# Hybrid decoder block on 8 cores: order of the value transposes, of one high part, of the output projection's last passes, and shorter norm chains

## The chip, the cores and the metric

One Trainium2 chip, all 8 cores, no traffic between the cores. Each core computes 128 of the 1024 output rows and gets its own causal window of the input, so that every core does the same amount of work. The metric is the time in microseconds of the slowest core.

## The reference

One layer, float32, SEQ = 1024 tokens of width 1024. What matters here, shortened:

```python
hn = rms_norm(x, norm_g); proj = hn @ w_in
# head group 1: gated DeltaNet, 6 heads of width 128, chunks of tokens
qkv = silu(causal_conv(g_q, g_k, g_v))          # taps of width 4
cq = l2_normalize(q) * 128**-0.5; ck = l2_normalize(k)
o_gdn = rms_norm(gated_delta_rule(cq, ck, cv, g_log, beta), gdn_norm_g) * silu(g_z)
# head group 2: mLSTM, 6 heads; head group 3: cross-attention, 4 heads, 256 memory tokens
h_ml  = rms_norm(mlstm(...) * sigmoid(m_o), mlstm_norm_g) * silu(m_z)
o_mem = softmax(xq @ mem_k.T * 128**-0.5) @ mem_v * silu(x_z)
mixed = concat([o_gdn, h_ml, o_mem])            # width 2048, 16 heads of 128
h_res = x + mixed @ w_out                       # (128 x 2048) @ (2048 x 1024) a core
return rms_norm(h_res, final_norm_g)
```

The scale of the query and its l2 norm are factors of a whole row, so they can be put on after the recurrence: the row's output is multiplied by one number of that row.

## The kernel before

**Products in three terms.** A float32 product is made of three reduced-precision matmuls: high x high, high x low, low x high. ScalarE writes the high parts (`split_hi` for weights, `turned_hi` for the mixed heads), VectorE writes the low parts by subtraction (`split_lo`, `lo_quarters`, `turned_lo`).

**Order by hand.** Each engine has its own instruction stream, written out in the order in which it is to run, with semaphores between the streams. An engine that waits holds everything behind it in its own stream. TensorE's stream is made of *units* of the input projection (`project`), cut in slices that fill the gaps of the DeltaNet head that is under way: `fill(h, step, cum)` puts a slice behind each step of the head. Heads are taken one after the other (h = 0 to 5): turn the values, invert a block triangular matrix (levels b4 to t6), then a serial chain over 8 chunks c with the steps r, y, s (L2202, L2208, L2221 on TensorE; L1690 `rhs`, L1697 `zed`, L1708 `state` on VectorE). In the last head the filling is not input projection but the output projection, six matmuls a step.

**Values of a head.** `values(h)` on TensorE (L1927) transposes the 8 chunks of values into two PSUM banks: half 0 (chunks 0 to 3) into bank 4, half 1 into bank 5. Bank 4 also holds the last product of head h-1 with its state (L2215) until ScalarE has copied it out (L1084, semaphore `g_cq`), so `values` waits for `g_cq` before both halves. `new_values` on ScalarE (L882) copies the halves back.

**End of a head.** ScalarE copies `og` (L1084), VectorE adds the attention part (L1724), ScalarE sums the squares (L1089). `finish_a` (VectorE, L1440) makes the mean square out of it in three one-column steps that also put on the query scale `sm11` squared; GpSimd takes the power -1/2 (`finish`, L698); `finish_b` multiplies the scale with the result (L1449) and then `og`, that number and the SiLU gate (L1451), and signals `g_done`.

**Output projection.** `out_order` lists 192 matmuls: 4 groups of 256 output columns (`OUT_PARTS` joins groups 0 and 1 to one part of 512), times 16 heads k in two rows r of 8, times 3 terms. Row r = 0 comes first, group by group. Of row r = 1 (k = 0 to 7) first k = 0 to 5 of all four groups, then k = 6 of all, then k = 7 of all. Heads enter by `turn(q)` (transposes, L2038), then `turned_hi(q)` on ScalarE (L1001), then `turned_lo(q)` on VectorE (L1435). q = 3 brings k = 4 and 5 of row 1, q = 4 brings k = 6 (the last mLSTM head), q = 5 brings k = 7 (the last DeltaNet head, which waits for its norm, `g_done`). In ScalarE's stream `turned_hi(3)` stands behind `m_first(5)`, which ends in a Sigmoid that needs a table load.

**Last steps.** For each output part: VectorE adds the residual (L1740), ScalarE sums squares (L1099). Then VectorE adds the three sums (L1748), scales and adds EPS (L1749), GpSimd takes the power (L730), VectorE and ScalarE scale one half each (L1753, L1103) of `y_gain`, which VectorE has made from `y` and the gain in two halves (L1743), and each half leaves by its own DMA.

## Time and profile before

| | us |
|---|---|
| median of 3 runs (lowest, highest) | 539.83 (539.11, 573.11) |
| the profiled execution's own time | 538.6 |
| its spans, cores 0 to 7 | 532.3, 534.9, 533.1, 536.3, 535.6, 533.2, 535.2, 532.3 |
| around the slowest span (538.6 less 536.3) | 2.3 |
| granted TensorE clock, share of full | 0.988 to 0.998 |
| TensorE busy, slowest core | 513.4 (96%) |
| VectorE busy | 393.3 (73%) |
| ScalarE busy | 318.0 (59%) |
| GpSimd busy | 34.4 (6%) |

A span runs from the first to the last instruction of one core. "Busy" is time in which the engine has at least one instruction under way. Matmuls overlap, so a matmul of 0.28 us does not cost TensorE 0.28 us; the distance between the starts of two matmuls does. In the rows below PE is TensorE's matmuls, DVE is VectorE, ACT is ScalarE, POOL is GpSimd, L12 is line 12 of the kernel before.

### The profile page before, as it was taken

Reading aid. Unit: us, or ns where it says so; the run is one execution under the profiler, and the core shown is the slowest. Engines: PE = TensorE matmul, PEld = TensorE weight load, DVE = VectorE, ACT = ScalarE, POOL = GpSimd, SP = SyncE. Lnnn points to the kernel's source line nnn. Section 1 sums busy time; section 2 is a strip of 40 time slices with the busy share of each in tenths; the row PEclk is TensorE's granted clock in tenths of the full one; section 3 lists DMA queues with packets and bytes.
Section 4 is the critical chain, followed back from the end, with each engine's and each line's share of the span. In section 5 each row is a group of like instructions: output and inputs, shape, how many; then the busy total and the mean of one; then the engine's idle time right before and its main releaser. Section 6 shows DMA issues by size and latency. Waiting matters only on the chain.

```text
span 535.6 us, 11668 instructions; the slowest of 8 cores (532.3 to 536.3 us)
## 1 busy us (share of the span) xinstructions
PE 512.4 (96%) x4772; PEld 467.8 (87%) x4772; DVE 393.0 (73%) x969; ACT 318.2 (59%) x667; POOL 34.4 (6%) x55
## 2 busy tenths in 40 slices
PE   4999999999999999999999999999999999999994
PEld 2668898889999889998899988899978999998994
DVE  2998897578276897675774869666779846787894
ACT  4978984445584528845076753278472758483832
POOL 3011100000010001000010100011000101000001
PEclk8999999999999999999999999999999999999998
DMA  8972244606004334003130133400422500373901
GB/s 189 346 262 80 80 135 126 233 1 231 6 2 158 89 95 153 2 2 89 40 131 0 33 133 92 158 4 1 158 89 72 179 0 1 99 238 93 300 4 40
DMA packets 25573, 55.44 MB, mean 104 GB/s; under 512 B 13616, under 2 KB 18480, under 8 KB 20528
## 3 DMA queue, kind: packets, MB, share of 16 engines
q1 hardware_dynamic: 25376, 54.44, 31.4%
q8 instruction: 37, 0.61, 0.5%
q10 hardware_dynamic: 144, 0.26, 0.1%
q14 instruction: 16, 0.13, 0.1%
HBM read 53.39 MB, written 1.31 MB: 102 GB/s over the span
## 4 chain that ended last, share of the span: by engine, by line
PE 66%; DVE 14%; ACT 10%; DMA 5%; issue 4%; POOL 0%; POOLq 0%; SPq 0%; DVEq 0%; ACTq 0%
PE ps L1767 29%; PE ps L1761 18%; DMA w_raw<-in_w_in 3%; DVE w_lo L1135 3%; ACT w_hi L788 2%; PE ps L2208 2%; PE ps L1782 2%; DMA w_raw<-in_w_mem_kv 2%; PE ps L2221 1%; PE ps L1923 1%; PE ps L2202 1%; PE ps L1836 1%; DVE kc L1245 1%; DVE vc L1245 1%; ACT gu_hi L778 1%
## 5 line engine op out<-in xcount | busy, mean ns | idle before, releaser
L1767 PE MATMUL ps<-w_hi,xn 128*128 128x256 f32 x1024 | 211.4, 293 | 0.3 <-ACT qraw L814 0.3
L1767 PEld LDWEIGHTS ps<-w_hi,xn 128*128 128x128 f32 x1024 | 164.6, 190 | 1.8 <-issue 0.5
L1767 PE MATMUL ps<-w_lo,xn 128*128 128x256 f32 x512 | 148.1, 289 | 0.0
L1761 PE MATMUL ps<-xn,w_hi 128*128 128x512 f32 x384 | 122.1, 398 | 0.5 <-DVE w_lo L1135 0.5
L1135 DVE TENSOR_TENSOR w_lo<-w_raw,w_hi 128x512 fp32r<-128x512 f32 x156 | 101.5, 681 | 5.5 <-ACT w_hi L788 4.1
L1767 PEld LDWEIGHTS ps<-w_lo,xn 128*128 128x128 f32 x512 | 97.4, 190 | 0.5
L1761 PEld LDWEIGHTS ps<-xn,w_hi 128*128 128x128 f32 x384 | 71.4, 189 | 16.4 <-DVE w_lo L1135 1.4
L788 ACT ACTIVATE w_hi<-w_raw 128x2048 fp32r<-128x2048 f32 x38 | 72.1, 1915 | 6.3 <-DMA w_raw<-in_w_mem_kv 3.3
L1761 PE MATMUL ps<-xn,w_lo 128*128 128x512 f32 x192 | 75.6, 394 | 0.0
L1761 PEld LDWEIGHTS ps<-xn,w_lo 128*128 128x128 f32 x192 | 36.4, 189 | 7.6
L1697 DVE TENSOR_SCALAR zed<-ps,sm 128x128 f32<-128x128 f32 x48 | 16.8, 349 | 26.0 <-PE ps L2208 25.6
L824 ACT ACTIVATE kend<-ps,wend 128x128 f32<-128x128 f32 x42 | 15.2, 362 | 29.9 <-PE ps L1767 29.8
L818 ACT ACTIVATE own<-ps,rstd_tiles 128x256 f32<-128x256 f32 x16 | 7.6, 473 | 31.7 <-PE ps L1767 31.7
L1690 DVE SCALAR_TENSOR_TENSOR rhs<-ps,tab,vc 128x128 f32<-128x128 f32 x42 | 14.6, 347 | 14.4 <-PE ps L2202 14.3
L1245 DVE SCALAR_TENSOR_TENSOR kc<-raw,first,kc 128x1024 f32<-128x1024 f32 x18 | 23.1, 1284 | 1.8 <-ACT kc L867 1.4
L1231 DVE TENSOR_TENSOR raw<-ps,r_row 128x512 f32<-128x512 f32 x24 | 16.3, 684 | 10.7 <-PE ps L1761 9.2
L1245 DVE SCALAR_TENSOR_TENSOR vc<-raw,first,vc 128x1024 f32<-128x1024 f32 x18 | 23.0, 1277 | 1.2 <-ACT vc L867 1.1
L1708 DVE SCALAR_TENSOR_TENSOR state<-state,tab,ps 128x128 f32<-128x128 f32 x36 | 12.5, 346 | 12.9 <-PE ps L2221 12.4
L2208 PE MATMUL ps<-rhs,minv_t 128*128 128x128 f32 x84 | 17.2, 285 | 1.5 <-DVE rhs L1690 1.2
L702 POOL TENSOR_TENSOR sm<-sm,minus_half 128x1 f32<-128x1 f32 x6 | 7.1, 1189 | 176.5 <-DVE sm L1418 176.5
L867 ACT ACTIVATE kc<-raw,first 128x1024 f32<-128x1024 f32 x6 | 6.9, 1152 | 18.8 <-DVE raw L1231 18.8
L986 ACT ACTIVATE mnd<-ps,tab 128x129 f32<-128x129 f32 x6 | 2.2, 371 | 26.7 <-PE ps L2007 26.7
(355 smaller groups left out, 1011.1 us busy)
## 6 DMA issues: line engine op xcount, KB each, us to landing
w_raw<-in_w_in SPq DMA_DIRECT2D x30, 1024.0 KB, 5.2
w_raw<-in_w_mem_kv SPq DMA_DIRECT2D x4, 1024.0 KB, 11.1
w_raw<-in_w_out SPq DMA_DIRECT2D x4, 1024.0 KB, 6.9
xn_raw<-in_w_out SPq DMA_DIRECT2D x4, 1024.0 KB, 9.6
x_in<-in_xt SPq DMA_DIRECT2D x7, 512.0 KB, 11.9
w_raw<-in_w_in SPq DMA_DIRECT2D x2, 512.0 KB, 11.0
mem_raw<-in_mem_t SPq DMA_DIRECT2D x1, 1024.0 KB, 11.4
mem_tok<-in_mem SPq DMA_DIRECT2D x2, 512.0 KB, 17.9
```

The lines of the kernel that those rows point to most:

```text
L788: act.activation(high_of(s)[:, :, cols], src, ACT.Copy).then_inc(w_hi_done, 1)
L824: act.activation(kend[:, part % 2, :], ps[:, bank, 0:P], ACT.Copy, scale=wend[:, n, part:part + 1])
L1135: ins = dve.tensor_tensor(low, raw_part, high_of(s)[at].bitcast(F32), ALU.subtract)
L1231: dve.tensor_tensor(raw[:, b, LEAD + half * HALF:LEAD + (half + 1) * HALF], ps[:, i % 2 if n else FIRST_BANKS[i], :], r_row[:, cols], ALU. ...
L1245: ins = dve.scalar_tensor_tensor(out=dst, in0=raw[:, b, FIRST + tap:FIRST + tap + SEQ], scalar=params[:, col:col + 1], in1=dst, op0=ALU.mu ...
L1690: dve.scalar_tensor_tensor(out=rhs[:, c % 2, :], in0=ps[:, 2, 0:P], scalar=tab[:, h, T_NE, c:c + 1], in1=vc[:, c, :], op0=ALU.mult, op1=AL ...
L1697: dve.tensor_scalar(zed[:, c % 2, :], ps[:, 3, 0:P], sm[:, late_row(h) if c < OWN else weight_row(h), c:c + 1], None, ALU.mult)\
L1708: ins = dve.scalar_tensor_tensor(out=state[:, :], in0=state[:, :], scalar=tab[:, h, T_L, c:c + 1], in1=ps[:, 6, 0:P], op0=ALU.mult, op1=AL ...
L1761: return pe.matmul(dst, (wh, wh, wl)[term][:, k, :], (xh, xl, xh)[term][:, k, :], start=(j == 0), stop=(j == UNIT - 1))
L1767: return pe.matmul(dst, (xh, xh, xl)[term][:, k, :], (wh, wl, wh)[term][:, k, :], start=(j == 0), stop=(j == UNIT - 1))
L1782: pe.matmul(ps[:, 7, 0:P + 1], kend[:, part % 2, :], vx[:, part % 2, :], start=(part == 0), stop=(part == OWN - 1)).then_inc(S["m_fed"], 1)
L2208: pe.matmul(ps[:, 3, 0:P], minv_t[:, c, :], vc[:, 0, :] if c == 0 else rhs[:, c % 2, :], start=True, stop=True).then_inc(S["g_y"], 1)
```

## The change

1. `VALUE_HALVES = (1, 0)`: TensorE transposes half 1 of the values first and waits for `g_cq` only ahead of half 0; ScalarE copies in that order.
2. `turned_hi(3)` moves on ScalarE from behind `m_first(5)` to inside it, ahead of the last Sigmoid.
3. Output row r = 1: groups 0, 1 and 2 as before in k = 0 to 5, k = 6, k = 7, but group 3 takes k = 0 to 3, then k = 4, then k = 5 to 7. So groups 0 to 2 are complete nine matmuls ahead of the end. `turn(4)` moves ahead of group 3's first matmul of this row (six matmuls sooner), `turn(5)` ahead of k = 6 of group 0 (three matmuls sooner in the list).
4. VectorE takes `turned_lo(4)` between `finish_a(5)` and `finish_b(5)`, where before it came behind both.
5. Norm of a DeltaNet head: the scale `sm11` goes into the square on ScalarE and into the gate on VectorE, in place, while GpSimd takes the power. `finish_a` has one small step and one 128x128 step in place of three small ones, `finish_b` loses one small step.
6. Final norm: 1/1024 goes into the squares, EPS is a fourth column of the sums (a memset before it), so L1749 falls away. The second half is not multiplied by the gain ahead of time (second L1743) but in one step with the norm, in place of L1753.

```diff
-                for half in range(2):                               # new_values, ScalarE
-                    act.wait_ge(S["g_vt"], 2 * h + half + 1)
+                for turned_now, half in enumerate(VALUE_HALVES):
+                    act.wait_ge(S["g_vt"], 2 * h + turned_now + 1)
...
                 if h == GH - 2:                                     # m_first, ScalarE
                     advance(min(st[0] + 1, units))
+                if h == GH - 1:
+                    turned_hi(3)
                 act.wait_ge(S["unit_out"], out_by_act(unit_of(*MO[h // 2], 0) + 1))
...
                     m_first(h, ALL_UNITS)
-                    turned_hi(3)
                     split_hi(LATE + 3)
...
-                act.activation(junk[:, :], og[:, :], ACT.Square, accum_out=sm[:, 12, 0:1]).then_inc(S["g_osq"], 1)
+                act.activation(junk[:, :], og[:, :], ACT.Square, scale=sm[:, 11, 0:1], accum_out=sm[:, 12, 0:1])\
+                    .then_inc(S["g_osq"], 1)
...
-                chain.done(dve.tensor_tensor(sm[:, 13, 0:1], sm[:, 11, 0:1], sm[:, 12, 0:1], ALU.mult))
-                chain.done(dve.tensor_tensor(sm[:, 14, 0:1], sm[:, 11, 0:1], sm[:, 13, 0:1], ALU.mult))
-                dve.tensor_scalar(sm[:, 15, 0:1], sm[:, 14, 0:1], 1.0 / P, EPS, ALU.mult, ALU.add).then_inc(S["g_oms"], 1)
+                dve.tensor_scalar(sm[:, 15, 0:1], sm[:, 12, 0:1], 1.0 / P, EPS, ALU.mult, ALU.add).then_inc(S["g_oms"], 1)
+                dve.wait_ge(S["z_silu"], h + 1)
+                chain.done(dve.tensor_scalar(own_of(O_GZ, h), own_of(O_GZ, h), sm[:, 11, 0:1], None, ALU.mult))
...
-                chain.done(dve.tensor_tensor(sm[:, 10, 0:1], sm[:, 11, 0:1], sm[:, 16, 0:1], ALU.mult))
-                dve.wait_ge(S["z_silu"], h + 1)
-                dve.scalar_tensor_tensor(out=own_of(O_GZ, h), in0=og[:, :], scalar=sm[:, 10, 0:1], in1=own_of(O_GZ, h),
+                dve.scalar_tensor_tensor(out=own_of(O_GZ, h), in0=og[:, :], scalar=sm[:, 16, 0:1], in1=own_of(O_GZ, h),
...
             finish_a(GH - 1)
+            turned_lo(4)
             finish_b(GH - 1)
             split_lo(LATE + 3)
-            turned_lo(4)
             turned_lo(5)
+            chain.done(dve.memset(sm[:, 25, len(OUT_PARTS):len(OUT_PARTS) + 1], EPS))
...
-            gained_half(0)
+            dve.tensor_tensor(y_gain[:, 0:HALF], y[:, 0:HALF], fg_row[:, 0:HALF], ALU.mult).then_inc(S["o_gain"], 1)
             dve.wait_ge(S["o_sq"], len(OUT_PARTS))
-            chain.done(dve.tensor_reduce(sm[:, 26, 0:1], sm[:, 25, 0:len(OUT_PARTS)], AX.X, ALU.add))
-            dve.tensor_scalar(sm[:, 27, 0:1], sm[:, 26, 0:1], 1.0 / D_MODEL, EPS, ALU.mult, ALU.add).then_inc(S["o_ms"], 1)
-            gained_half(1)
+            dve.tensor_reduce(sm[:, 26, 0:1], sm[:, 25, 0:len(OUT_PARTS) + 1], AX.X, ALU.add).then_inc(S["o_ms"], 1)
             dve.wait_ge(S["o_rs"], 1)
-            dve.wait_ge(S["o_gain"], 2)
-            dve.tensor_scalar(y[:, HALF:], y_gain[:, HALF:], sm[:, 28, 0:1], None, ALU.mult).then_inc(S["o_last"], 1)
+            dve.scalar_tensor_tensor(out=y[:, HALF:], in0=y[:, HALF:], scalar=sm[:, 28, 0:1], in1=fg_row[:, HALF:],
+                                     op0=ALU.mult, op1=ALU.mult).then_inc(S["o_last"], 1)
...
-                if h:                                               # values, TensorE
-                    pe.wait_ge(S["g_cq"], h)
-                for half in range(2):
+                for half in VALUE_HALVES:
                     pe.wait_ge(S["g_pair"], 2 * h + half + 1)
+                    if h and half == 0:
+                        pe.wait_ge(S["g_cq"], h)
...
-                         + [(1, i, k, term) for first, last in ((0, 6), (6, 7), (7, 8)) for i in range(GROUPS)
+                         + [(1, i, k, term) for i, first, last in
+                            ((0, 0, 6), (1, 0, 6), (2, 0, 6), (3, 0, 4), (0, 6, 7), (1, 6, 7), (2, 6, 7), (3, 4, 5),
+                             (0, 7, 8), (1, 7, 8), (2, 7, 8), (3, 5, 8))
                             for k in range(first, last) for term in range(TERMS)])
...
-            output(len(out_order) - 2 * GROUPS * TERMS - 12)
+            output(out_order.index((1, 3, 0, 0)))
             turn(4)
-            output(len(out_order) - 2 * GROUPS * TERMS + 3)
+            output(out_order.index((1, 0, 6, 0)))
             turn(5)
             output(len(out_order))
```

## Rows read from the trace of the kernel before

**Rows 1.** Spans of the cores and their granted clock.

```profile
core 3: 536.3 us, clock 0.988
```

**Rows 2.** Core 3, one stretch: length, busy time of PE, PEld, DVE, ACT, POOL (instructions).

```profile
500.00:527.00 27.00, 25.76 (x213) 24.79 (x212) 22.30 (x64) 13.07 (x22) 1.08 (x2) 1.00 0.34 105
```

**Rows 3.** Timeline, core 3, values of head 1: start, length, instruction, [idle before, releaser].

```profile
172.33 0.36 ACT L1084 ACTIVATE og<-ps,tab 128x128 f32<-128x128 f32 x1
172.79 1.07 PE L1935 MATMUL ps<-ident,vc 128*128 128x128 f32 x8 [0.38 <-issue]
```

**Rows 4.** Timeline, core 3, later waits in heads 1, 3 and 4.

```profile
180.42 0.17 DVE L1483 TENSOR_TENSOR block_step<-b_pairs,b_inv 64x14 f32<-64x14 f32 x1 [0.41 <-DMA b_pairs<-cut]
206.44 0.35 PE L1767 MATMUL ps<-w_hi,xn 128*128 128x256 f32 x1 [0.31 <-ACT qraw L814]
339.34 0.39 PE L1815 MATMUL ps<-xn,w_hi 128*128 128x264 f32 x1 [0.42 <-DVE raw L1231]
416.60 0.73 PE L2154 MATMUL ps<-xx,odd 32*32 32x16 f32 x64 [0.16 <-DVE xx L1631]
```

**Rows 5.** Timeline, last head's chain, core 3; the last row is core 4.

```profile
508.93 1.28 ACT L976 ACT_TABLE_LOAD   x1
510.44 0.61 ACT L1001 ACTIVATE mx_hi<-ps,first 128x128 fp32r<-128x128 f32 x2
511.08 0.61 DVE L1435 SCALAR_TENSOR_TENSOR mx_lo<-ps,first,mx_hi 128x128 fp32r<-128x128 f32 x2 [0.63 <-ACT mx_hi L1001]
512.00 0.49 PE L2208 MATMUL ps<-rhs,minv_t 128*128 128x128 f32 x2 [0.67 <-DVE rhs L1690]
...
510.27 0.61 DVE L1435 SCALAR_TENSOR_TENSOR mx_lo<-ps,first,mx_hi 128x128 fp32r<-128x128 f32 x2 [0.18 <-ACT mx_hi L1001]
```

**Rows 6.** Timeline, core 3: norm of the last DeltaNet head and its way in.

```profile
523.67 0.31 ACT L1089 ACTIVATE junk<-og 128x128 f32<-128x128 f32 x1 [0.90 <-DVE og L1724]
524.11 0.16 DVE L1443 TENSOR_TENSOR sm<-sm 128x1 f32<-128x1 f32 x1 [0.47 <-ACT junk L1089]
524.73 0.54 POOL L698 TENSOR_TENSOR sm<-sm,minus_half 128x1 f32<-128x1 f32 x1 [2.77 <-DVE sm L1445]
525.50 0.35 DVE L1451 SCALAR_TENSOR_TENSOR own<-og,sm,own 128x128 f32<-128x128 f32 x1
526.69 0.27 PE L2038 MATMUL ps<-ident,own 128*128 128x128 f32 x1
```

**Rows 7.** Timeline, core 3: from the output sums to the end.

```profile
528.95 1.35 DVE L1740 TENSOR_TENSOR y<-ps,x_own 128x512 f32<-128x512 f32 x3 [1.20 <-PE ps L2082]
529.67 0.63 ACT L1099 ACTIVATE own<-y 128x512 f32<-128x512 f32 x1 [2.31 <-DVE y L1740]
...
530.70 0.40 ACT L1099 ACTIVATE own<-y 128x256 f32<-128x256 f32 x1
531.22 0.16 DVE L1748 TENSOR_REDUCE sm<-sm 128x1 f32<-128x3 f32 x1 [0.20 <-ACT own L1099]
531.41 0.15 DVE L1749 TENSOR_SCALAR sm<-sm 128x1 f32<-128x1 f32 x1
531.49 0.68 DVE L1743 TENSOR_TENSOR own<-y,fg_row 128x512 f32<-128x512 f32 x1
531.65 0.92 POOL L730 TENSOR_TENSOR sm<-sm,minus_half 128x1 f32<-128x1 f32 x1 [6.38 <-DVE sm L1749]
532.60 0.72 ACT L1103 ACTIVATE y<-own,sm 128x512 f32<-128x512 f32 x1 [1.41 <-POOL sm L730]
532.60 0.48 DVE L1753 TENSOR_SCALAR y<-own,sm 128x512 f32<-128x512 f32 x1 [0.43 <-POOL sm L730]
```

**Rows 8.** Timeline, core 3: the same GpSimd power in head 1, and VectorE beside it.

```profile
205.16 1.28 DVE L1245 SCALAR_TENSOR_TENSOR vc<-raw,first,vc 128x1024 f32<-128x1024 f32 x1
205.32 1.52 POOL L702 TENSOR_TENSOR sm<-sm,minus_half 128x1 f32<-128x1 f32 x1 [29.22 <-DVE sm L1418]
```

**Rows 9.** Timeline, core 3: an activation from SBUF whose scale is a column.

```profile
353.56 0.40 ACT L778 ACTIVATE gu_hi<-upper,g_hi 128x128 fp32r<-128x128 f32 x1
```

More of the change, by code:

```diff
@@ L218 @@
 QUARTERS = 4
+VALUE_HALVES = (1, 0)
 X_BUF = [0, 1, 2, 3, 4, 5, 6, 1]
@@ L729, in _ @@
             pool.wait_ge(S["o_ms"], 1)
-            pool.tensor_tensor(sm[:, 28, 0:1], sm[:, 27, 0:1], minus_half[:, 0:1], ALU.pow).then_inc(S["o_rs"], 1)
+            pool.tensor_tensor(sm[:, 28, 0:1], sm[:, 26, 0:1], minus_half[:, 0:1], ALU.pow).then_inc(S["o_rs"], 1)
         @block.scalar
@@ L1098, in _ @@
                 cols = slice(first * WCOLS, (last + 1) * WCOLS)
-                act.activation(y_sq[:, cols], y[:, cols], ACT.Square,
+                act.activation(y_sq[:, cols], y[:, cols], ACT.Square, scale=float(D_MODEL) ** -0.5,
                                accum_out=sm[:, 25, i:i + 1]).then_inc(S["o_sq"], 1)
@@ L1720, in gdn @@
                 dve.wait_ge(S["q_rq"], h + 1)
-                dve.tensor_scalar(sm[:, 11, 0:1], sm[:, 9, 0:1], SCALE, None, ALU.mult)
+                chain.done(dve.tensor_scalar(sm[:, 11, 0:1], sm[:, 9, 0:1], SCALE, None, ALU.mult))
                 dve.wait_ge(S["g_att"], h + 1)
@@ L1740, in _ @@
                 dve.tensor_tensor(y[:, cols], src, x_own[:, cols], ALU.add).then_inc(S["o_y"], 1)
-            def gained_half(i):
-                cols = slice(i * HALF, (i + 1) * HALF)
-                dve.tensor_tensor(y_gain[:, cols], y[:, cols], fg_row[:, cols], ALU.mult).then_inc(S["o_gain"], 1)
             dve.wait_ge(S["o_y"], len(OUT_PARTS))
-            gained_half(0)
+            dve.tensor_tensor(y_gain[:, 0:HALF], y[:, 0:HALF], fg_row[:, 0:HALF], ALU.mult).then_inc(S["o_gain"], 1)
             dve.wait_ge(S["o_sq"], len(OUT_PARTS))
-            chain.done(dve.tensor_reduce(sm[:, 26, 0:1], sm[:, 25, 0:len(OUT_PARTS)], AX.X, ALU.add))
-            dve.tensor_scalar(sm[:, 27, 0:1], sm[:, 26, 0:1], 1.0 / D_MODEL, EPS, ALU.mult, ALU.add).then_inc(S["o_ms"], 1)
-            gained_half(1)
+            dve.tensor_reduce(sm[:, 26, 0:1], sm[:, 25, 0:len(OUT_PARTS) + 1], AX.X, ALU.add).then_inc(S["o_ms"], 1)
             dve.wait_ge(S["o_rs"], 1)
-            dve.wait_ge(S["o_gain"], 2)
-            dve.tensor_scalar(y[:, HALF:], y_gain[:, HALF:], sm[:, 28, 0:1], None, ALU.mult).then_inc(S["o_last"], 1)
+            dve.scalar_tensor_tensor(out=y[:, HALF:], in0=y[:, HALF:], scalar=sm[:, 28, 0:1], in1=fg_row[:, HALF:],
+                                     op0=ALU.mult, op1=ALU.mult).then_inc(S["o_last"], 1)
         @block.tensor
```

## The prediction

> **What bounds the kernel now.** I read the spans first: core 3 is the slowest with 536.3 us [rows 1], and since each core does the same work, what shortens core 3 shortens the metric until another core is the last (core 4 has 535.6, the table above). Then the busy shares in that table: TensorE is busy for 96% of the span. So a step on another engine is worth only what TensorE waits for it, except behind the last matmul. The list of what TensorE waited for has few entries between 160 and 480 us, 3.1 us in all; the largest is the 0.38 us before the value transposes, in heads 1, 3 and 4 alike (one of three stands in [rows 3]; on cores 0 and 4 I found the same three). In the last head TensorE is busy for 25.76 of 27 us [rows 2], and 0.67 us of what is missing is one wait [rows 5]. The last matmul starts at 529.26 on the timeline; from there to 536.3 the chain of waits runs through VectorE, ScalarE and GpSimd [rows 7], and each step there counts in full. So the change has three places: the values, one wait in the last head, and the tail. One matmul of 256 columns costs TensorE 25.76/213 = 0.12 us [rows 2].
>
> **Values in the other order: 3 x 0.38 = 1.14 us of waiting goes, and I keep about none of it.** In head 1 ScalarE ends its copy of `og` at 172.33 + 0.36 = 172.69 and the transposes start at 172.79 after 0.38 us of idleness [rows 3]. Four transposes take half of 8 x 0.12 us = 0.46 us, longer than the wait, so with half 1 first the wait for `g_cq` is met when half 0 comes. Half 1 needs no more than it did; half 0 now stands behind half 1's `g_pair`, which is the last of both, but VectorE made it before the chain's last step, and TensorE had passed a later step when it came here. Then who is late next? In head 1 TensorE next waits at 206.44, 0.31 us for ScalarE's copy; in head 3 at 339.34, 0.42 us for VectorE; in head 4 at 416.60, 0.16 us for VectorE [rows 4]. If TensorE comes 0.38 us sooner and the releaser does not, it waits 0.38 us longer there. The releaser is a chain that starts with `og`: VectorE adds it, cuts the blocks, they go out and back by DMA, and VectorE waits for that DMA at 180.42 [rows 4], then runs without a wait for TensorE until past the row at 206.44. `og` itself waits for ScalarE, not for the transposes. So that chain does not move with TensorE. In heads 1 and 4 (there a like DMA wait of 1.30 us stands ahead) I keep 0.
>
> **Shorter norm of heads 0 to 4.** From the first small step to GpSimd's start it is 524.73 - 524.11 = 0.62 us before; with one step in place of three, 0.62 less 2 x 0.19 (the distance of two such steps, 524.11 to 524.30 on the timeline) = 0.24 us. The scaling of the gate runs while GpSimd takes the power: its nearest row is a 128x128 step of 0.28 us (mask times column, 503.06 on the timeline), the power takes 0.54 us [rows 6], so it is hidden; uncovered it would cost 0.28 us. `finish_b` loses 0.19. VectorE saves 2 x 0.19 + 0.19 = 0.57 us a head. In heads 1 and 4 this ends in the longer wait for the DMA. In head 3 VectorE does not wait for the DMA, the blocks' return was issued at 320.04 and took 2.2 to 2.9 us in other heads, while VectorE took it up at 322.57: so at most 0.3 us of the 0.57 gets through to the wait at 339.34. Both edits together in heads 1 to 5: 0 to 0.3 us, of which I take 0.1, next to the end that two of three waits show. The wait for `z_silu` that `finish_a` now has is old: ScalarE makes that gate ahead of `og` in its own stream.
>
> **High part 3 sooner.** ScalarE loads Sigmoid's table from 508.93 for 1.28 us, and only then writes the high part at 510.44; VectorE waits 0.63 us for it, and TensorE 0.67 us for the `rhs` behind it [rows 5]. In the new order the high part starts at 508.93, is there at 509.54, and VectorE goes on at about 510.48: 0.6 us sooner, less what separates it from its earlier steps; I take 0.5, since TensorE's wait is 0.67. The Sigmoid comes 0.5 us later, its first reader 516.97: covered. Behind it on ScalarE stands the last weight split, 0.25 us later, whose reader on VectorE comes at 518.35: covered. TensorE's `turn(3)` had ended by 506.97, so ScalarE does not wait at the new place. But on core 4 VectorE waited only 0.18 us [rows 5], on the others too: there the term is 0.2. Core 3 is the slowest and counts: 0.5; bounds 0.2 and 0.67.
>
> **Tail, up to the last matmul.** Old times of core 3. `turn(4)` starts at 523.84, six matmuls sooner. The square of `og` now has its scale in a column. It took 0.31 us [rows 6]; an activation of that size from SBUF with a column took 0.40 [rows 9], so 0.09 more. (The Trainium skill, "ScalarE: Activation LUTs", section What ACT_TABLE_LOAD costs, puts each pointer operand at 93 ns; the rows agree, and it speaks against this edit, small as it is. At no charge the norm would come 0.09 us sooner.) The small step starts at 524.20, the power at 524.44 and ends at 524.98. VectorE scales the gate 524.27 to 524.55, takes low part 4 (ScalarE's high part is there at 524.54) to 524.95, and `finish_b` runs 525.01 to 525.36. Before it ended at 525.50 + 0.35 = 525.85 [rows 6]. TensorE has 12 matmuls behind `turn(4)`, 523.95 to 525.35: it meets `turn(5)` with under 0.1 us to wait. That turn then starts at 525.42 where it started at 526.69 [rows 6]; high and low part 5 are there at 526.5; 12 matmuls last until 526.93, so nothing waits, and 18 more make the last one start at 528.91 instead of 529.26. 0.35 us.
>
> **Tail, behind the last matmul.** Groups 0 and 1 are complete 12 matmuls before the end (3 before), so their sum starts near 527.90 (528.95 before [rows 7]) and is off the path. ScalarE's three squares ran 529.67 to 531.19 in one piece of 1.5 us [rows 7]; now only the last, of 0.49 us with its read-out, follows the last sum: 528.91 + 0.39 (last matmul to sum, 528.56 to 528.95) = 529.30, sum 0.41, square 529.74 to 530.23. VectorE's product with the gain, 0.69 us, starts at 529.74 too and ends at 530.43, so it and not the square holds the reduction: 530.40 for 531.22 [rows 7], 0.82 us sooner (the 0.35 included). Without L1749 the power starts 0.24 us after the reduction's start, as it did after L1749's, at 530.64; before it was 531.65. The power took 0.92 us beside the second product with the gain [rows 7] and 0.54 us where VectorE was idle [rows 6]. In head 1 it took 1.52 us and ended 0.40 us after a VectorE step of 1.28 us that had begun 0.16 us before it [rows 8]; at the end likewise, 532.57 is 0.40 us behind 531.49 + 0.68 [rows 7]. So it waits for such a step, and with nothing beside it takes 0.54: end 531.18, final steps at 531.21 for 532.60, 1.39 us sooner. VectorE's final step grows from 0.48 to 0.69 us (the length of the product with the gain), still no longer than ScalarE's 0.72 beside it [rows 7]: 0, at most 0.1. Tail: 1.4 us, bounds 0.8 and 1.5. The lower one leaves the power at 0.92 and puts the slower final step on the path.
>
> (The Trainium skill, "SBUF — State Buffer", section Who interferes with whom: a VectorE instruction with two SBUF inputs, or one in a two-port mode such as `tensor_scalar`, shuts GpSimd out until it ends, while `tensor_reduce` never does. Rows 8 agree on the first. By the second, the in-place scaling in `finish_a` would hold up the power beside it: to 524.55 + 0.40 = 524.95, which is no later than the 524.98 above. So the sum stays as it is by either.)
>
> **Sum.** 1.4 + 0.5 + 0.1 = 2.0 us. Span 536.3 - 2.0 = 534.3, plus 2.3 around it = 536.6, against 538.6. That execution lay 1.2 us under the median of the runs, 539.83, so I forecast 539.8 - 2.0 = 537.8. If core 4, with its 0.2 for the high part, sets the time, the gain is 1.7 and this is 538.1.
>
> **Rivals.**
> - *The gain of the values is kept (0.15).* The releasers of [rows 4] move along with TensorE. For it: in head 2 no such wait stands. Against: the DMA wait in the same rows. It gives 1.04 us more: 536.8.
> - *The tail gives its lower bound (0.15).* For it: `finish_b` and TensorE meet at `turn(5)` within 0.1 us, and the gain product holds the reduction. 0.8 + 0.5 + 0.1: 538.4.
> - *No change to be seen (0.08).* The runs lie 0.7 us apart without the highest; another core late at the high part can eat the rest: 539.8.
> - *Slower (0.07).* VectorE now waits for ScalarE's high part 4 ahead of `finish_b`, and behind `turn(5)` stand all the last 30 matmuls with nothing to fill in. Each microsecond by which that high part comes after 524.6 is one of TensorE idleness. It decides from 2.0 us on, at 526.6; ScalarE would have to be held by something not in the trace, where it sat idle 0.76 us before that copy. With 2.7 us: 540.5.
> - My forecast has the rest, 0.55.
>
> **Numbers.** Own range of the forecast 537.2 to 538.6. The range for 8 in 10 takes in the two faster and smaller cases and the scatter of the runs: 535.8 to 539.8. Beyond 2% (10.8 us, about what a measurement of this kernel can tell from no change) no case reaches: faster 0.01, within 0.97, slower 0.02.
>
> **What would show it.** Right: no idleness before L1935 in heads 1, 3, 4, and TensorE's wait at the row of 206.44 grown from 0.31 to about 0.69; VectorE's 0.63 before the mixed heads' low part 3 gone and TensorE's 0.67 down to 0.2; GpSimd's last power 0.54; one square behind the last sum; last matmul to final step 2.3 us for 3.34. Wrong: if the wait at 206.44 stays at 0.31, the values' gain got through; if GpSimd's power stays at 0.92, its neighbour was not the cause; if `turn(5)` has idleness of over 0.3 us, the norm is late.

## The result and the profile after

| | before | after |
|---|---|---|
| median | 539.83 us | 537.04 us (7 runs) |
| the profiled execution's own time | 538.6 | 536.76 |
| its slowest span | 536.3 (core 3) | 535.0 (core 4) |

The ratio of after to before is 0.9952, with a 95% interval of 0.9937 to 0.9967: 2.6 us faster, bounds 1.8 and 3.4. The forecast was 2.0 us. Two of the seven runs before and one of the seven after were slow ones (573, 573 and 587 us), and the ratio leaves them out. In what follows "0.54 us for 0.92" means 0.54 us now, 0.92 before or forecast.

Spans differ by more than the change: before they go from 532.3 to 536.3 us over the cores, after from 530.2 to 535.0. So I compare stretches that start and end on the same instruction: VectorE's last sum of `og` (L1724 before, L1725 after), once in each head. From one of these sums to the next is a head; behind the last one is the tail. Each number is the median of the eight cores, worked out from the timeline's starts.

| us | before | after | difference |
|---|---|---|---|
| head 1 | 69.42 | 69.06 | -0.36 |
| head 2 | 73.04 | 73.05 | 0 |
| head 3 | 74.39 | 73.91 | -0.48 |
| head 4 | 70.97 | 70.94 | 0 |
| head 5 | 61.77 | 61.53 | -0.24 |
| tail, to the final steps' start | 9.25 | 7.85 | -1.40 |
| final steps' start to the end | 3.82 | 4.02 | +0.20 |

Together 2.28 us. Ahead of the first of these sums the change touches little, but there the cores scatter most: it starts at 169.67 to 173.15 us before and at 170.21 to 173.82 us after. What the change does there these traces can't show, and the 2.28 leaves it out.

The tail of core 4 after the change, from the timeline (columns as in [rows 6] and [rows 7]; PEld is TensorE's weight load, ACTq and SPq are the issues of the output transfers by ScalarE and SyncE). Its `og` sum starts at 523.08, that of [rows 6] at 523.35 on core 3, so 0.27 us is to be taken off [rows 6] and [rows 7] to lay them beside these:

```profile
523.93 0.15 DVE L1446 TENSOR_SCALAR sm<-sm 128x1 f32<-128x1 f32 x1 [0.56 <-ACT junk L1091]
524.00 0.28 DVE L1448 TENSOR_SCALAR own<-own,sm 128x128 f32<-128x128 f32 x1
524.16 0.54 POOL L699 TENSOR_TENSOR sm<-sm,minus_half 128x1 f32<-128x1 f32 x1 [2.52 <-DVE sm L1446]
524.31 0.35 DVE L1438 SCALAR_TENSOR_TENSOR mx_lo<-ps,first,mx_hi 128x128 fp32r<-128x128 f32 x1
524.74 0.35 DVE L1452 SCALAR_TENSOR_TENSOR own<-og,sm,own 128x128 f32<-128x128 f32 x1
525.21 0.14 PEld L2034 LDWEIGHTS ps<-ident,own 128*128 128x128 f32 x1 [0.22 <-DVE own L1452]
525.24 0.30 PE L2034 MATMUL ps<-ident,own 128*128 128x128 f32 x1
...
527.80 1.02 DVE L1742 TENSOR_TENSOR y<-ps,x_own 128x512 f32<-128x512 f32 x2 [1.46 <-PE ps L2080]
528.75 0.28 PE L2080 MATMUL ps<-xn,mx_lo 128*128 128x256 f32 x1
529.06 0.42 DVE L1742 TENSOR_TENSOR y<-ps,x_own 128x256 f32<-128x256 f32 x1 [0.24 <-PE ps L2080]
529.52 0.69 DVE L1744 TENSOR_TENSOR own<-y,fg_row 128x512 f32<-128x512 f32 x1
529.55 0.40 ACT L1102 ACTIVATE own<-y 128x256 f32<-128x256 f32 x1
530.13 0.15 DVE L1746 TENSOR_REDUCE sm<-sm 128x1 f32<-128x4 f32 x1
530.36 0.54 POOL L731 TENSOR_TENSOR sm<-sm,minus_half 128x1 f32<-128x1 f32 x1 [5.65 <-DVE sm L1746]
530.93 0.72 ACT L1106 ACTIVATE y<-own,sm 128x512 f32<-128x512 f32 x1 [0.89 <-POOL sm L731]
530.93 0.75 DVE L1748 SCALAR_TENSOR_TENSOR y<-y,sm,fg_row 128x512 f32<-128x512 f32 x1 [0.66 <-POOL sm L731]
531.68 0.40 ACTq L1108 DMA_DIRECT2D out<-y  x1
531.71 0.35 SPq L651 DMA_DIRECT2D out<-y  x1
```

The reader is to see four things. The power takes 0.54 us for 0.92 [rows 7]. One square stands behind the last sum, not three. `turn(5)` comes 2.16 us behind the `og` sum for 3.34, and there is still 0.22 us of idleness before it. The two output transfers are now issued side by side, 0.75 and 0.78 us behind the final steps' start; before it was 0.52 (VectorE's half) and 0.75.

The same transfers in the list of DMA issues (last column: median us from issue to landing), core 0 before, then core 4 after:

```profile
out<-y SPq DMA_DIRECT2D x1, 256.0 KB, 2.3
out<-y ACTq DMA_DIRECT2D x1, 256.0 KB, 2.7
```

```profile
out<-y ACTq DMA_DIRECT2D x1, 256.0 KB, 2.6
out<-y SPq DMA_DIRECT2D x1, 256.0 KB, 2.9
```

And what the 16 DMA engines did meanwhile, core 4 before (window 531.78:535.78), then core 4 after (530.93:534.93). Both windows begin with the final steps; each digit is the busy share of 0.1 us, in tenths:

```profile
DMA  0000000000020388999999999795100000000000
DMA  0000000000030000499889998999993000000000
```

The two transfers share the engines and keep them nearly full: 1.6 to 1.7 us from the first packet to the end of the last (medians of the cores), before and after. What moved is the first packet, from 1.33 to 1.60 us behind the final steps' start. (The single 2 and 3 at 1.1 us are a fetch of 8 KB of instructions.)

High part 3 in the last head, core 3 after (it answers to [rows 5]). It now stands ahead of the Sigmoid's table load (L979), and neither the low part nor the `rhs` behind it waits:

```profile
508.25 0.62 ACT L1004 ACTIVATE mx_hi<-ps,first 128x128 fp32r<-128x128 f32 x2
508.89 1.28 ACT L979 ACT_TABLE_LOAD   x1
...
509.23 0.60 DVE L1438 SCALAR_TENSOR_TENSOR mx_lo<-ps,first,mx_hi 128x128 fp32r<-128x128 f32 x2
510.36 0.40 PE L2206 MATMUL ps<-rhs,minv_t 128*128 128x128 f32 x2
```

### The profile page after: what moved, and what is told of

Its sections match the earlier page's. It is cut to its first block, busy times and chain, and to the rows that moved or that the text cites. A ratio compares the mean times of both kernels' runs of the same rounds, so it can differ in the third digit from the quotient of the medians.

```text
span 535.0 us, 11659 instructions; the slowest of 8 cores (530.2 to 535.0 us)
## 1 busy us (share of the span) xinstructions
PE 513.6 (96%) x4772; PEld 468.5 (88%) x4772; DVE 391.1 (73%) x956; ACT 318.5 (60%) x667; POOL 34.1 (6%) x55
## 3 DMA queue, kind: packets, MB, share of 16 engines
HBM read 53.39 MB, written 1.31 MB: 102 GB/s over the span
## 4 chain that ended last, share of the span: by engine, by line
PE 55%; DVE 21%; ACT 10%; DMA 8%; issue 5%; POOL 0%; SPq 0%; POOLq 0%; DVEq 0%; ACTq 0%
PE ps L1763 28%; PE ps L1757 10%; DVE w_lo L1138 4%; ACT w_hi L789 3%; DMA w_raw<-in_w_in 3%; DVE kc L1248 2%; PE ps L2206 2%; DMA w_raw<-in_w_out 2%; PE ps L1778 2%; DMA w_raw<-in_w_mem_kv 1%; PE ps L2219 1%; PE ps L1832 1%; PE ps L1919 1%; DVE raw L1234 1%; PE ps L2200 1%
```

## Heads 1 and 3: what sets their length

TensorE's 0.38 us before the value transposes is gone in heads 1, 3 and 4. But its wait at the row of 206.44 [rows 4], which I had said would grow, did not; core 0 after:

```profile
206.89 0.36 PE L1763 MATMUL ps<-w_hi,xn 128*128 128x256 f32 x1 [0.30 <-ACT qraw L815]
```

That wait could not grow: TensorE and VectorE have met some 4 us ahead of it, in the inversion of the block matrix (L2173 before, L2174 in the experiment e1_values below, L2171 after), and behind that place both move together. There TensorE waits for VectorE where VectorE is late. Core 6 before, core 0 of e1_values, core 4 after:

```profile
201.80 0.69 PE L2173 MATMUL ps<-xx,minv_t 32*32 32x32 f32 x32 [0.68 <-DVE xx L1653]
202.53 0.69 PE L2174 MATMUL ps<-xx,minv_t 32*32 32x32 f32 x32 [0.50 <-DVE xx L1654]
203.52 0.69 PE L2171 MATMUL ps<-xx,minv_t 32*32 32x32 f32 x32 [0.66 <-DVE xx L1654]
```

On core 0 of the kernel before and of the changed kernel TensorE does not wait there.

The prediction stood on VectorE's wait for a DMA at 180.42 on core 3 [rows 4]. Core 0 before has the same instruction without such a wait (the `og` sums that open and close head 1, and between them the first block step):

```profile
169.90 0.29 DVE L1724 TENSOR_TENSOR og<-og,ps 128x128 f32<-128x128 f32 x1 [3.40 <-ACT og L1084]
177.04 0.15 DVE L1483 TENSOR_TENSOR block_step<-b_pairs,b_inv 64x14 f32<-64x14 f32 x1
239.31 0.29 DVE L1724 TENSOR_TENSOR og<-og,ps 128x128 f32<-128x128 f32 x1 [1.77 <-ACT og L1084]
```

Of eight cores only 1, 3 and 6 waited there before. On core 6 it was 0.93 us, and head 1 took 241.60 - 171.48 = 70.12 us for the 69.41 of core 0:

```profile
171.48 0.29 DVE L1724 TENSOR_TENSOR og<-og,ps 128x128 f32<-128x128 f32 x1 [3.40 <-ACT og L1084]
179.63 0.17 DVE L1483 TENSOR_TENSOR block_step<-b_pairs,b_inv 64x14 f32<-64x14 f32 x1 [0.93 <-DMA b_pairs<-cut]
241.60 0.29 DVE L1724 TENSOR_TENSOR og<-og,ps 128x128 f32<-128x128 f32 x1 [1.78 <-ACT og L1084]
```

So two chains run side by side through a head, and the later one sets it: VectorE's, which can be late by itself or by its DMA, and TensorE's. The next three experiments separate them.

## Experiments

e1 to e4 change the kernel before, e5 to e10 the changed kernel. Each ran beside the kernel before on its chip; "ratio" is to that kernel. All ratios lie within 2% of 1, and most differences here are under what a time can tell, so the verdicts rest on the stretches above, which repeat within 0.03 us on most cores (head 2, which no edit shortens, has a median of 73.03 to 73.05 us in all twelve kernels). "+8.37" means 8.37 us behind the last `og` sum; for transfers the text says behind what.

**e1_values: the order of the halves alone.**

```diff
+VALUE_HALVES = (1, 0)
-                if h:
-                    pe.wait_ge(S["g_cq"], h)
-                for half in range(2):
+                for half in VALUE_HALVES:
                     pe.wait_ge(S["g_pair"], 2 * h + half + 1)
+                    if h and half == 0:
+                        pe.wait_ge(S["g_cq"], h)
```

> The kernel before with the values turned half 1 first, nothing else. Measure: distance from one head's sum of og on VectorE to the next head's, median of the cores; before it is 69.40 us from head 0 to 1, 74.39 from head 2 to 3 and 61.76 from head 4 to 5. Theory A (the next wait belongs to VectorE's chain, and two edits must come together): the three waits of 0.38 us ahead of the transposes go, but head 1 gains only what VectorE itself waited for TensorE, about 0.24 us (69.16), its wait for ScalarE's copy grows from 0.31 to about 0.44, and head 3 gains nothing (74.39), its wait for VectorE grows from 0.45 to about 0.83. Theory B (the edit carries its gain by itself): head 1 gains 0.37 (69.03), head 3 0.38 (74.01), and the later waits stay as they are. Total by A 0.2 us, by B 0.8 to 1.1 us.

Measured: 539.5 us, ratio 0.9998 (0.9979 to 1.0017). Head 1 69.11 (-0.31), head 3 74.39 (0): theory A in both, but its wait of 0.44 us for ScalarE's copy in head 1 did not come, it stayed at 0.30 to 0.32. In head 3 TensorE, 0.38 us sooner, waits that much longer for VectorE's `raw`, 0.83 us for 0.45:

```profile
339.27 0.39 PE L1816 MATMUL ps<-xn,w_hi 128*128 128x264 f32 x1 [0.83 <-DVE raw L1232]
```

**e2_norm: the shorter norm of the DeltaNet heads alone** (shortened; it also makes VectorE wait for the end of its step that writes `sm11`, as the changed kernel does).

```diff
-act.activation(junk[:, :], og[:, :], ACT.Square, accum_out=sm[:, 12, 0:1])
+act.activation(junk[:, :], og[:, :], ACT.Square, scale=sm[:, 11, 0:1], accum_out=sm[:, 12, 0:1])
...
-(three one-column steps in finish_a, one in finish_b)
+dve.tensor_scalar(sm[:, 15, 0:1], sm[:, 12, 0:1], 1.0 / P, EPS, ALU.mult, ALU.add)
+dve.tensor_scalar(own_of(O_GZ, h), own_of(O_GZ, h), sm[:, 11, 0:1], None, ALU.mult)
```

> The kernel before with the shorter norm of a DeltaNet head alone, values in the old order. Theory A: in head 3 VectorE comes 0.5 us sooner to the place where TensorE waited 0.45 us for it, so head 3 gains 0.45 us (73.94) though nothing of TensorE's own was changed; in head 1 VectorE then waits 0.25 us longer for TensorE and nothing is gained (69.40). In the tail the norm ends 0.4 us sooner. Theory B (the gain of head 3 came from the transposes): head 3 gains at most 0.1 us (74.3).

Measured: 539.06 us, ratio 0.9977 (0.9959 to 0.9996). Head 1 69.4 on the least disturbed cores (0), head 3 73.91 on three cores (-0.48; the others 74.08 to 75.06, with a later first block step, 6.79 us and more behind the `og` sum for 6.62), tail -0.35: theory A. On core 5 the blocks are back in time (the first block step comes at 6.85 us for 7.14) and head 1 still takes 69.41 us. On core 0 VectorE comes 0.4 us sooner in head 1 and gets nothing, because there the DMA is late, 7.65 us behind the `og` sum:

```profile
171.69 0.29 DVE L1723 TENSOR_TENSOR og<-og,ps 128x128 f32<-128x128 f32 x1 [3.42 <-ACT og L1084]
179.34 0.17 DVE L1482 TENSOR_TENSOR block_step<-b_pairs,b_inv 64x14 f32<-64x14 f32 x1 [0.94 <-DMA b_pairs<-cut]
241.35 0.29 DVE L1723 TENSOR_TENSOR og<-og,ps 128x128 f32<-128x128 f32 x1 [1.80 <-ACT og L1084]
```

**e3_values_norm: both together.**

> Both edits of the two runs before it in one kernel. Theory A: head 1 gains 0.37 us (69.03), more than the 0.24 and 0 of the edits alone, because TensorE and VectorE come sooner by about the same; head 3 gains 0.5 us (73.90), only 0.05 more than by the norm alone. Theory B: the sum of the two runs before it in each head.

Measured: 538.16 us, ratio 0.9970 (0.9957 to 0.9983). Head 1 69.03 to 69.06 on the three least disturbed cores (median 69.47, late DMAs), head 3 73.94, tail -0.35: theory A.

With these runs the heads can be written down. Let s be the time from the `og` sum to the first block step. Head 1, from the timelines:

```
kernel, core        s      head 1    s + 61.97
e2_norm, 5          6.85   69.41     68.82
before, 0           7.14   69.41     69.11
e2_norm, 0          7.65   69.66     69.62
before, 6           8.15   70.12     70.12
e3_values_norm, 1   6.80   69.03     68.77
after, 0            6.87   69.04     68.84
e1_values, 1        7.15   69.11     69.12
after, 4            8.03   70.01     70.00
```

Head 1 is the later of s + 61.97 (VectorE's chain) and a floor of TensorE: 69.40 with the old order of the values, 69.03 with the new. The new order lowers the floor by 0.37; the norm has VectorE ready at an s of about 6.7 (where it waits, its start less its wait, as 8.03 - 1.31 on core 4 after), and s goes down from 7.14 as far as the DMA lets it (its earliest return here was at 6.8). That is why the norm alone gives nothing and the values alone give 0.31 of 0.38. Head 3 has s + 67.28 and no floor that was met, so only the norm counts (7.13 to 6.62, with 74.39 to 73.91). Head 2 is at 73.04 on nearly all cores, with s from 6.7 to 8.7: TensorE's. Head 4 is at the DMA: s is 7.6 to 9.6 in every run, with and without the change.

**e4_high: high part 3 alone.**

```diff
+                if h == GH - 1:
+                    turned_hi(3)
                 act.wait_ge(S["unit_out"], ...)
...
-                    turned_hi(3)
                     split_hi(LATE + 3)
```

> The kernel before with the high part of turn 3 written ahead of the last Sigmoid, nothing else. Expected: head 5 (61.76 us from its first to its last sum of og, median of the cores) gains 0.2 us on most cores and up to 0.5 on a core where the last weights land late; heads 1 to 4 unchanged; the tail unchanged at 9.25 us from og to the final step. Rival: the later Sigmoid or weight split takes it back and head 5 stays at 61.76.

Measured: 539.39 us, ratio 0.9997 (0.9982 to 1.0013). Head 5 61.50 for 61.77 (-0.27) on all but one core; tail and other heads unchanged. The one is core 2 with 61.90. There, as on core 3 before, ScalarE was late because weights of the output projection landed late. Core 3 before, then core 2 of e4_high with what TensorE waited for:

```profile
505.14 1.92 ACT L788 ACTIVATE w_hi<-w_raw 128x2048 fp32r<-128x2048 f32 x1 [1.62 <-DMA w_raw<-in_w_out]
506.01 1.92 ACT L788 ACTIVATE w_hi<-w_raw 128x2048 fp32r<-128x2048 f32 x1 [2.53 <-DMA w_raw<-in_w_out]
509.83 0.49 PE L2003 MATMUL ps<-mkq 128*128 128x128 f32 x2 [0.38 <-ACT mdm L972]
```

The kept traces price such a lateness in both orders. In the old one it counts in full: the high part 0.43 us late on core 3 before made head 5 62.21 us, 0.98 us late on core 2 of e1_values 62.76. In the new one about 0.9 us are free, then it counts by another way, the `mdm` that ScalarE writes ahead of the high part: 1.05 us late on core 3 after, 61.64; 1.33 on core 2 of e4_high, 61.90; 1.50 on core 6 of e9_cut_384, 62.09.

**e5_old_order: the change with the old order of the output groups**, and low part 4 behind `finish_b`.

```diff
-            ((0, 0, 6), (1, 0, 6), (2, 0, 6), (3, 0, 4), (0, 6, 7), (1, 6, 7), (2, 6, 7), (3, 4, 5), ...
+[(1, i, k, term) for first, last in ((0, 6), (6, 7), (7, 8)) for i in range(GROUPS) ...
...
-            turned_lo(4)
             finish_b(GH - 1)
             split_lo(LATE + 3)
+            turned_lo(4)
```

> The changed kernel with the groups completed in the old order, turn(4) and turn(5) at their old places, and low part 4 behind finish_b. The last norms stay as changed. Counted from VectorE's last sum of og, the changed kernel starts its final steps at +7.85 and the kernel before at +9.25. Theory A (the shorter norm gives 0.35, the single power 0.38, L1749's absence 0.2, and the rest comes from the order, because with the old order the three squares of ScalarE again stand in one piece of 1.5 us behind the last sums and hold the reduction): reduction at about +7.5, final steps at +8.35, 0.5 us later than in the changed kernel, so 537.5 us. Theory B (the order moved only idle time, the product with the gain holds the reduction in any case): final steps at +7.9, 537.1 us.

Measured: 538.9 us, ratio 0.9972 (0.9952 to 0.9991). Final steps at +8.37 (8.34 to 8.39 on the eight cores), end 4.04 behind them: theory A. Beside e3_values_norm (+8.90, no high part moved, which leaves the tail as it is by e4_high) it prices the final norm at 0.53, beside the changed kernel (+7.85) the order at 0.52.

**e6_product_beside_power: VectorE's second product with the gain back beside the power.**

```diff
+            dve.tensor_tensor(y_gain[:, HALF:], y[:, HALF:], fg_row[:, HALF:], ALU.mult)
             dve.wait_ge(S["o_rs"], 1)
-            dve.scalar_tensor_tensor(out=y[:, HALF:], in0=y[:, HALF:], scalar=sm[:, 28, 0:1], in1=fg_row[:, HALF:], ...
+            dve.tensor_scalar(y[:, HALF:], y_gain[:, HALF:], sm[:, 28, 0:1], None, ALU.mult)
```

> The changed kernel with VectorE's second product with the gain put back beside GpSimd's last power, and the final step a tensor_scalar of one input again. Theory A (GpSimd's power is held until 0.40 us after the VectorE step of two inputs beside it): power 0.92 us, final steps at +8.23 after og's last sum for +7.85, VectorE's final step 0.48 for 0.75, its DMA issued 0.25 us ahead of ScalarE's again, and from the final steps to the end of the span 3.82 us for 4.02: net 0.18 us later than the changed kernel, 537.2 us. Theory B (the power was long because of what it read or of L1749 ahead of it, not because of its neighbour): power 0.54, final steps at about +7.85, end 0.2 us sooner, 536.85 us.

Measured: 538.01 us, ratio 0.9966 (0.9945 to 0.9988). Core 4:

```profile
529.35 0.15 DVE L1746 TENSOR_REDUCE sm<-sm 128x1 f32<-128x4 f32 x1
529.42 0.68 DVE L1747 TENSOR_TENSOR own<-y,fg_row 128x512 f32<-128x512 f32 x1
529.58 0.92 POOL L731 TENSOR_TENSOR sm<-sm,minus_half 128x1 f32<-128x1 f32 x1 [5.65 <-DVE sm L1746]
530.53 0.72 ACT L1106 ACTIVATE y<-own,sm 128x512 f32<-128x512 f32 x1 [1.26 <-POOL sm L731]
530.53 0.48 DVE L1750 TENSOR_SCALAR y<-own,sm 128x512 f32<-128x512 f32 x1 [0.43 <-POOL sm L731]
531.05 0.34 SPq L651 DMA_DIRECT2D out<-y  x1
```

The power ends at 530.50, 0.40 us behind the product's end, as the prediction had read out of [rows 7, 8]. Final steps at +8.23 on half of the cores, at +8.34 on the other half, whose last matmuls have the slower pace (last section); end 3.78 behind them: theory A. Theory B's power of 0.54 us did not come, so it was the neighbour.

**e7_low_after_norm: the change with low part 4 taken behind `finish_b` and the last `split_lo`.**

> The changed kernel with low part 4 taken behind finish_b and the last low split of the weights, as before. Theory A (its place matters, because the 30 matmuls behind turn(5) need it early): finish_b still ends at +2.01 after og's last sum, low part 4 comes at about +2.7 where TensorE wants it at about +2.4, TensorE waits about 0.3 us and the final steps start at +8.15 for +7.85: 537.3 us. Theory B (VectorE waited for ScalarE's high part 4 ahead of finish_b, the slower rival in small): finish_b ends sooner than +2.01, turn(5) starts sooner than +2.16, and the final steps come at +7.75: 536.9 us.

Measured: 538.38 us, ratio 0.9966 (0.9947 to 0.9986). Final steps at +8.17 (theory A: +8.15). The cause is only partly the one named: `finish_b` ends at +2.08 for +2.01, the first matmul behind `turn(5)` is 0.14 us late for low part 4 (0.26 us behind the turn for 0.12), and the other 0.1 is the pace of the last matmuls (last section), slow here on all eight cores. Against the two cores of the changed kernel with the same pace (+7.96) the low part costs 0.21 us. Whether the edit also brought the slow pace isn't shown. The new order without the early low part gives 0.20 of e5_old_order's 0.52 us.

**e8_two_pieces: VectorE's final step and transfer in two pieces** (shortened).

```diff
+for i in range(2):
+    cols = slice(HALF + i * HALF // 2, HALF + (i + 1) * HALF // 2)
     dve.scalar_tensor_tensor(out=y[:, cols], ...) -> sp.dma_start(out[:, cols], y[:, cols])
```

> The changed kernel with VectorE's final step cut into two steps of 256 columns and its transfer into two of 128 KB, the first issued when the first step ends. Theory A (the 0.20 us that came back behind the final steps, 4.02 us for 3.82, is the later start of VectorE's transfer, 0.78 us after the final steps' start for 0.52): with the first piece issued at about +0.40 the end is again at 3.8 us behind the final steps, or better, 536.8 us. Theory B (the two transfers share the queues when both start together, or each issue costs SP 0.35 us of its own, so that the last piece starts 0.1 to 0.4 us later than the whole did): 4.0 us or more, 537.1 to 537.4 us.

Measured: 537.36 us, ratio 0.9945 (0.9924 to 0.9966). VectorE's two steps take 0.88 us for 0.75; the pieces are issued at +0.51 and +0.91, and the end stays at 4.05 behind the final steps: theory B. The DMA engines do start as early as before the change (first packet at 1.33), but the three transfers together take 1.85 us for 1.6 to 1.7, and the early start is used up. Core 4 (530.03:534.03):

```profile
DMA  0000000000000679989998999899400000000000
```

Why the same bytes take longer in three transfers isn't shown.

**e9_cut_384: the output cut at column 384** (shortened).

```diff
-act.activation(y[:, 0:HALF], y_gain[:, 0:HALF], ...); dve.scalar_tensor_tensor(out=y[:, HALF:], ...)
+act.activation(y[:, 0:CUT], y_gain[:, 0:CUT], ...); dve.scalar_tensor_tensor(out=y[:, CUT:], ...)   # CUT = 384
```

> The changed kernel with the output cut at column 384 instead of 512: VectorE's product with the gain and ScalarE's final step and transfer have 384 columns, VectorE's final step and transfer 640. In the changed kernel both transfers are issued at +0.75 and +0.78 after the final steps' start and the end comes 4.02 us after it; in the kernel before they were issued at +0.52 and +0.75 and the end came at 3.82. Both times the first issue lies 3.27 to 3.30 us before the end. Theory A (the 512 KB of both transfers fill the DMA engines without a gap, so that the first issue sets the end): ScalarE's step takes 0.57 us, its transfer is issued at +0.60, VectorE's 0.94 later; the end comes at +3.87; the shorter product lets the reduction start 0.05 us sooner, at the last square: final steps at +7.80 after og's last sum; together 0.2 us under the changed kernel, 536.8 us. Theory B (the last issue sets the end): issued at +0.97 for +0.78, the end comes at +4.2; 0.15 us above the changed kernel, 537.2 us.

Measured: 537.7 us, ratio 0.9962 (0.9948 to 0.9976). Transfers issued at +0.64 and +0.91, end 3.96 behind the final steps; both theories miss, A by 0.09 and B by 0.24. Of A's miss about half is its input: ScalarE's step took 0.61 us for 0.57, so the first transfer was issued at +0.64 for +0.60, and A's rule, 3.27 to 3.30 us from the first issue to the end, then gives 3.91 to 3.94. The first packet came at 1.49, between 1.33 and 1.60, and the engines were busy for 1.65 us. So the rule fits here; e8_two_pieces (3.54) shows that it doesn't hold for any number of transfers. From the `og` sum to the end of the span 11.79 us for 11.89.

**e10_gpsimd_product: GpSimd makes the product of half 0 and the gain.**

```diff
+            pool.wait_ge(S["o_y"], 1)
+            pool.tensor_tensor(y_gain[:, 0:HALF], y[:, 0:HALF], fg_row[:, 0:HALF], ALU.mult)
...
-            dve.tensor_tensor(y_gain[:, 0:HALF], y[:, 0:HALF], fg_row[:, 0:HALF], ALU.mult)
+            dve.tensor_tensor(y_gain[:, HALF:], y[:, HALF:], fg_row[:, HALF:], ALU.mult)
```

> The changed kernel with the product of half 0 and the gain on GpSimd behind the first sum, and VectorE making the product of half 1 in its place, so that its final step is a tensor_scalar of one input again. GpSimd's nearest step, 128x1024, takes 1.92 us in this kernel, so the product some 0.96. Theory A (steps of two inputs on VectorE and on GpSimd shut each other out): GpSimd gets in between VectorE's second and third sum, at about +5.8 after og's last sum, and holds VectorE's last sum from +5.98 until about +6.75; final steps at about +8.6 for +7.85, the end behind them 3.8 us for 4.02: 0.55 us slower than the changed kernel, 537.6 us. Theory B (only GpSimd gives way): the last sum keeps its place, final steps at +7.85 and the end at 3.8: 0.22 us faster, 536.8 us.

Measured: 537.05 us, ratio 0.9941 (0.9925 to 0.9957). Final steps at +8.06, end 3.65 behind them. Both theories miss; core 1:

```profile
524.91 1.27 POOL L731 TENSOR_TENSOR own<-y,fg_row 128x512 f32<-128x512 f32 x1 [3.85 <-DVE y L1744]
525.40 0.43 DVE L1744 TENSOR_TENSOR y<-ps,x_own 128x256 f32<-128x256 f32 x1 [0.24 <-PE ps L2082]
525.86 0.87 DVE L1746 TENSOR_TENSOR own<-y,fg_row 128x512 f32<-128x512 f32 x1
526.65 0.14 DVE L1748 TENSOR_REDUCE sm<-sm 128x1 f32<-128x4 f32 x1
```

VectorE's sum, which reads PSUM and one SBUF tensor, runs its usual 0.43 us inside GpSimd's product. VectorE's own product, which reads two SBUF tensors, overlaps it for 0.32 us and takes 0.87 for 0.69. From the `og` sum to the end it is 11.70 us, against 11.79 in e9_cut_384, 11.89 after and 13.07 before: the shortest tail of all. Not all of the short end need be the edit's: this is the only kernel in which no core fetches instructions behind the final steps (no digit at 1.1 us, where core 4 before and after have one), and its end scatters least, 3.62 to 3.65 us. Core 4 (528.27:532.27):

```profile
DMA  0000000000000488999999999894000000000000
```

As a time this isn't distinguishable from the changed kernel (the intervals overlap), so I call it no winner.

## Why the prediction was right, and where it was wrong

**The tail (1.4, bounds 0.8 to 1.5): right by step, but 0.2 of it comes back.** Measured to the final steps' start: 1.40 (1.29 on the two cores with the slower pace of the last section). Its parts: `finish_b` ended 2.01 us behind the `og` sum, as worked out; the reduction came 0.83 us sooner for 0.82, the power's start 1.02 for 1.01, the power 0.54. The runs price it as norm 0.35, final norm 0.53, order 0.52. Two terms inside were off. `turn(5)` has 0.22 us of idleness for "under 0.1", and the last matmul starts at +5.67 for +5.56; the last sum made up for it, starting 0.31 us behind that matmul where I had taken 0.39. And the slower final step was put at 0 to 0.1 us, because it was to be no longer than ScalarE's 0.72 us beside it. It took 0.75 us, and 0.20 came back: the transfers behind it, not the step, were what the end waited for. In the seven kernels in which VectorE's transfer is issued 0.52 us and ScalarE's 0.75 us behind the final steps' start (before, e1 to e4, e6, e10) the end comes 3.62 to 3.83 us behind it, in the three with 0.78 and 0.75 (after, e5, e7) 4.02 to 4.04 (medians of the eight cores; single cores of e2 and e3 reach 4.22 and 4.10). e6_product_beside_power, which puts the old final step back, gets the old end back. The DMA rows show why: the two transfers fill the same engines together, and with the first issue 0.23 us later (0.75 for 0.52) the first packet comes 0.27 us later. I had priced an instruction by its own length and not by what it starts.

**Values and norm (0.1, bounds 0 to 0.3): wrong.** Measured 0.36 in head 1 and 0.48 in head 3, 0.84 together. The step that failed is "in heads 1 and 4 I keep 0": it took core 3's DMA wait at 180.42 as the releaser's cause for all cores. Five of eight cores had no such wait, and there VectorE's chain is free to come sooner. In head 4, where all eight cores wait for the DMA, the 0 was right. The second failure is the bound "at most 0.3" for head 3, worked out from how long the blocks' return takes in other heads: in head 3 that DMA was not late on most cores and the full 0.5 us came through. The predicted sign (a wait at 206.44 grown to 0.69) did not show, because that row lies behind the place where the two chains meet, so it can't tell which of them is late: it is 0.30 to 0.31 us on every core before and after, with and without a late DMA. And the two edits are worth more together in head 1 (0.36) than one by one (0.31 and 0): each lowers one of two chains that were 0.29 us apart. The rival "the gain of the values is kept" was nearer in amount (1.04 more; 0.74 came), but by luck: the 0.48 of head 3 is the norm's, and in heads 3 and 4 TensorE's 0.38 did turn into waits.

**High part 3 (0.5; 0.2 on other cores): right for a core whose weights are in time, wrong in the choice.** 0.24 to 0.27 on most cores. "Core 3 is the slowest and counts" was the mistake: its 0.63 us of waiting belonged to that execution, in which weights landed late (1.62 us of waiting on ScalarE). After the change core 4 is the slowest, in other executions it is another one. That core 3 took 62.21 us before and 61.64 after is no test of the 0.5, since its lateness differed (0.43 and 1.05 us). By the rows of e4_high the move gives 0.27 us and as much of the lateness as fits into 0.9 us: an estimate of 0.7 us for core 3 as it was before.

**Sum.** 2.0 forecast, 2.28 by stretches, 2.6 (1.8 to 3.4) by the ratio. That the total fits is partly luck: 0.26 us too much for the high part and 0.20 too much for the end made up for part of the 0.74 us missing in the heads. The slower rival had its mechanism in small: low part 4 waits for ScalarE's high part ahead of `finish_b`, but stays inside the 0.54 us of GpSimd's power (524.31 to 524.66 in the rows above), and taking it later costs 0.21 us at equal pace of the matmuls.

## What to carry to other kernels

Where every core runs the same program, read a wait on all cores before you build on it: one that stands on three of eight says little of the other five, where another chain may set the end. Give each stretch its two chains and their distance, because edits on both are worth more than their sum alone. Price an instruction ahead of the last transfers by when their first packet can start, and let small steps run under another engine's latency. A wait that lies behind the meeting of two chains does not tell which of them is late.

## What the runs showed of the hardware

- GpSimd's power ends 0.40 us behind the end of a VectorE step of two SBUF inputs that began 0.16 us ahead of it (0.92 us for 0.54, in before and e6_product_beside_power alike). Who begins first decides: the VectorE step that makes 1.52 us of a power in [rows 8] leaves the next power at 0.54 us, where it begins 0.04 us behind it. In the twelve kernels all 384 powers of the first kind take 1.51 to 1.53 us and all 480 of the second 0.54 to 0.56. Core 3 before:

```profile
207.59 0.54 POOL L710 TENSOR_TENSOR sm<-sm,minus_half 128x1 f32<-128x1 f32 x1 [0.75 <-DVE sm L1575]
207.63 1.27 DVE L1245 SCALAR_TENSOR_TENSOR vc<-raw,first,vc 128x1024 f32<-128x1024 f32 x1
```

- A VectorE sum that reads PSUM and one SBUF tensor is not delayed by GpSimd's product (0.43 us inside 1.27), a product of two SBUF tensors is (0.87 for 0.69). Whether the sum delays GpSimd's product isn't shown: no run has that product without it. The Trainium skill, "SBUF — State Buffer", section Who interferes with whom, names the two SBUF inputs as what matters; the trace agrees here. Whether a `tensor_scalar` in place holds GpSimd up as well stays open: it ended at 524.28, 0.40 us later is 524.68, and the power ended at 524.70 in any case.
- The return of the cut blocks by DMA comes 6.8 to 9.2 us behind the `og` sum in head 1, with the same program and the same bytes; of that scatter each 0.1 us above the floor is 0.1 us of the head.
- The last 256-column matmuls follow each other at 0.113 us on six cores of the changed kernel (last record at +5.67) and at 0.118 us on the other two (+5.77) and on all cores of e7_low_after_norm, at a granted clock of 1.00 in either. What decides it stays open.
